# Expert results added to token rows by accumulating DMAs, in place of a result table that a last stage gathers

**Trace summary.** One profiled execution on the slowest core, in us unless ns is written; L12 is line 12 of the kernel. 1 busy time (PEld: TensorE's weight loads), 2 busy tenths in 40 slices (PEclk: granted clock), 3 DMA queues, 4 the chain that ended last, 5 costly groups with the idle time before them and its releaser, 6 DMA issues. The chain is left out here.

```text
span 6478.3 us, 85877 instructions
## 1 busy us (share of the span) xinstructions
PE 5417.6 (84%) x25755; PEld 4358.4 (67%) x25756; DVE 3405.5 (53%) x5592; ACT 2235.8 (35%) x3745; POOL 648.4 (10%) x643
## 2 busy tenths in 40 slices
PE   7699999667887869793589998999998988999970
PEld 2588988546665657673477876777776767877760
DVE  1554000256766754344355557766556586566557
ACT  1411111156766720121232335433334353233331
POOL 0000000011211100003110001110001010000004
PEclk8799999889999989886799999999999989999995
DMA  5212212246535433331364449655447596445348
GB/s 185 72 68 75 72 69 74 80 146 187 166 118 166 153 112 117 126 120 49 121 205 150 160 153 301 227 199 175 147 161 236 194 314 201 151 166 202 134 167 314
DMA packets 692346, 1009.53 MB, mean 156 GB/s; under 512 B 36417, under 2 KB 516910, under 8 KB 682196
## 3 DMA queue, kind: packets, MB, share of 16 engines
q1 hardware_dynamic: 610644, 733.47, 33.4%
q0 software_dynamic: 58208, 231.53, 11.1%
q10 hardware_dynamic: 23328, 42.48, 1.7%
HBM read 771.53 MB, written 235.81 MB: 155 GB/s over the span
## 5 line engine op out<-in xcount | busy, mean ns | idle before, releaser
L1830 DVE TENSOR_TENSOR x_wl<-x_raw,x_wh 128x2048 fp32r<-128x2048 f32 x444 | 1012.2, 2288 | 479.5 <-ACT x_wh L1749 479.5
L1994 PE MATMUL x_psb<-x_wh,x_xh 128*128 128x512 f32 x2592 | 1038.9, 401 | 17.0 <-issue 9.6
L1997 PE MATMUL x_psb<-x_wh,x_xl 128*128 128x512 f32 x2592 | 1019.7, 393 | 0.0
L1749 ACT CAST x_wh<-x_raw 128x2048 fp32r<-128x2048 f32 x444 | 839.1, 1909 | 506.7 <-PE x_psb L1997 352.0
L1996 PE MATMUL x_psb<-x_wl,x_xh 128*128 128x512 f32 x2268 | 893.5, 394 | 0.0
L1994 PE MATMUL x_psb<-x_wh,x_ah 128*128 128x512 f32 x1296 | 545.7, 421 | 103.9 <-DVE x_al L1856 102.9
L1994 PEld LDWEIGHTS x_psb<-x_wh,x_xh 128*128 128x128 f32 x2592 | 492.9, 190 | 123.8 <-issue 14.4
L1997 PEld LDWEIGHTS x_psb<-x_wh,x_xl 128*128 128x128 f32 x2592 | 492.2, 190 | 105.0
L1997 PE MATMUL x_psb<-x_wh,x_al 128*128 128x512 f32 x1296 | 528.4, 408 | 0.0
L1996 PEld LDWEIGHTS x_psb<-x_wl,x_xh 128*128 128x128 f32 x2268 | 432.8, 191 | 84.1
L955 DVE TENSOR_REDUCE t_mx<-t_pss 128x1 f32<-128x512 f32 (+3 forms) x640 | 381.0, 609 | 187.2 <-PE t_pss L1011 99.0
(11 more groups left out here) (314 smaller groups left out, 8878.3 us busy)
## 6 DMA issues: line engine op xcount, KB each, us to landing
x_raw<-in_w_gate_up SPq DMA_DIRECT2D x592, 512.0 KB, 5.3
x_raw<-in_w_down SPq DMA_DIRECT2D x296, 512.0 KB, 4.8
y_d<-t_blank SPq DMA_DIRECT2D x8, 12288.0 KB, 57.5
y_d<-x_y ACTq DMA_DIRECT2D x162, 256.0 KB, 5.0
x_brow<-in_b_gate_up POOLq DMA_DIRECT2D x37, 1024.0 KB, 5.8
zt_d<-j_z SPq DMA_DIRECT2D x144, 256.0 KB, 2.1
wm<-in_w_mod SPq DMA_DIRECT2D x12, 2048.0 KB, 7.9
j_raw<-in_w_in POOLq DMA_DIRECT2D x22, 1024.0 KB, 6.3
```

The costliest lines, as they stand in the source:

```text
L1749: nc.scalar.copy(wh[i % RAW][:, :, :], raw[:, i % RAW]).then_inc(whi, 1)
L1830: nc.vector.tensor_tensor(wl[i % RAW][:, :, :], raw[:, i % RAW], wh[i % RAW][:, :, :].bitcast(F32), ALU.subtract).then_inc(wlo, 1)
L1994: nc.tensor.matmul(out, still, wk, start=(k == 0), stop=False)
L1997: ins = nc.tensor.matmul(out, low[:, k, t], wk, start=False, stop=False)
```

**Old kernel.**

| what | us |
|---|---|
| time, median of 3 runs | 6478.9 (6478.0 to 6487.86) |
| the profiled execution, its time | 6480.37 |
| its span in the profile | 6478.3 |
| TensorE matmuls, busy | 5417.6 (84%) |
| VectorE, busy | 3405.5 (53%) |
| ScalarE, busy | 2235.8 (35%) |
| GpSimd, busy | 648.4 (10%) |
| first and last gather of combine, start | 6316.7 and 6454.1 |
| last result of the expert stage on VectorE, start | 6293.04 |

**Reference program.**

```python
def routed_experts(h, w_router, b_router, w_gate_up, b_gate_up, w_down, b_down):
    ...
    logits = (xt @ w_router).astype(jnp.float32) + b_router.astype(jnp.float32)
    top_v, top_i = lax.top_k(logits, TOP_K)
    probs = jax.nn.softmax(top_v, axis=-1)
    ...
    w_s = probs.reshape(-1)[order]
    group_sizes = jnp.bincount(eid, length=N_EXPERTS).astype(jnp.int32)
    xs = xt[tok_s]
    gu = lax.ragged_dot(xs, w_gate_up, group_sizes) + b_gate_up[eid_s]
    gate, up = gu[:, :D_FF], gu[:, D_FF:]
    gate = jnp.minimum(gate, SWIGLU_LIMIT)
    up = jnp.clip(up, -SWIGLU_LIMIT, SWIGLU_LIMIT)
    act = (up + 1.0) * (gate * jax.nn.sigmoid(SWIGLU_ALPHA * gate))
    y = lax.ragged_dot(act, w_down, group_sizes) + b_down[eid_s]
    out = jnp.zeros((T, D), y.dtype).at[tok_s].add(y * w_s[:, None].astype(y.dtype))
    ...
# in reference():
        x = x + gate_f * rms_norm(f, g_post_ffn[l])
```

**Change tried.** The token table holds pairs of token number and weight; a place without a token holds a number from 2048 on, so that it points to rows behind the real ones, and `u2_d` and the new tables have 512 such rows. The weight goes into the gated product and into the down bias, so that `y` is already weighted. GpSimd issues, for each tile and half, an indirect DMA that adds `y` to rows of one of two tables `f_d` (one for each half of the columns), zeroed during attention; for tiles without tokens it adds two rows. The numbers and weights in use are a copy `cur`, which GpSimd makes at the start of a slot, once the adds of the slot before have landed. Combine loads the sums with plain DMAs, four buffers deep, and its weighting and gathers are gone. `g.y_d` is gone.

```diff
-            rows = (SLOTS + 1) * SLOT // HEADS
+            for half in range(2):
+                sp.dma_start(g.f_d[half].rearrange("(p n) d -> p n d", p=P),
+                             blank[:, :].unsqueeze(1).to_broadcast([P, (T + SLOT) // P, BANK])).then_inc(filled, 16)
+            sp.dma_start(g.u2_d[T:, :].rearrange("(p n) (k d) -> p (n k) d", p=P, k=2),
+                         blank[:, :].unsqueeze(1).to_broadcast([P, SLOT // P * 2, BANK])).then_inc(filled, 16)
             with sp.Fori(0, HEADS) as h:
-                sp.dma_start(g.y_d[ds(h * rows, rows), :].rearrange("(p n) (k d) -> p (n k) d", p=P, k=2),
-                             blank[:, :].unsqueeze(1).to_broadcast([P, rows // P * 2, BANK])).then_inc(filled, 16)
...
-        zeros = sb("d_zeros", [P, (SLOTS + 1) * SLOT // P], I32)
+        unused = sb("d_unused", [SLOTS + 1, SLOT, 2], I32)
+        pair = sb("d_pair", [P, C, 2], I32)
...
-            nc.gpsimd.memset(zeros[:, :], 0).then_inc(cleared, 1)
+            link(nc.gpsimd.memset(unused[:, :, :], 0))
+            nc.gpsimd.iota(unused[:, :, 0], [[1, SLOT]], base=T, channel_multiplier=0).then_inc(cleared, 1)
...
-                                                 tokid[:, t:t + 1], None).then_inc(scattered, 16)
+                                                 pair[:, c, :], None).then_inc(scattered, 16)
...
+            link(nc.vector.tensor_copy(pair[:, :, 0].rearrange("p (t k) -> p t k", k=TOPK),
+                                       tokid[:, :].to_broadcast([P, NT, TOPK])))
+            link(nc.vector.tensor_copy(pair[:, :, 1].bitcast(F32).rearrange("p (t k) -> p t k", k=TOPK), g.prob[:, :, :]))
...
-        tok = sb("x_tok", [P, JT], I32)
+        tok = sb("x_tok", [P, JT, 2], I32)
+        cur = sb("x_cur", [P, JT, 2], I32)
...
+        weight = lambda j: cur[:, j, 1:2].bitcast(F32)
...
+            nc.gpsimd.memset(y[:, :, :], 0.0).then_inc(empty, 1)
+            pool.wait_ge(empty, 1)
...
             def body(s, n, after):
+                e = expert(pool, s + 1)
+                nc.gpsimd.tensor_copy(cur[:, :, :], tok[:, :, :]).then_inc(curready, 1)
+                pool.wait_ge(curready, s + 1)
+                pool.sem_inc(tokseen, 1)
                 with pool.If(after > 0):
-                    e = expert(pool, s + 1)
                     for j in range(JT):
                         pool.wait_ge(xin[j], s * 16 + 16)
                     pool.wait_ge(wlo, s * PIECES + (RAW + 4))
@@ -1736,14 +1747,37 @@
                     pool.wait_ge(dl, s * (3 * CH * JT) + 3 * CH * JT)
                     biases(e)
 
+
+                def add(c, j, rows=P):
+                    b = bank(c, j)
+                    nc.gpsimd.indirect_dma_start(g.f_d[c - CH], bass.IndirectOffsetOnAxis(ap=cur[0:rows, j, 0:1], axis=0),
+                                                 y[0:rows, b, :], None, compute_op=ALU.add).then_inc(stored[b], 16)
+
+                def out(c, j):
+                    pool.wait_ge(yout, s * (2 * JT) + (place(c - CH, j) + 1))
+                    pool.sem_inc(yseen, 1)
+                    add(c, j)
+
+                def skip(c, js):
+                    pool.sem_inc(yout, len(js))
+                    for j in js:
+                        add(c, j, 2)
+
+                for c in (CH, CH + 1):
+                    down_from_last(pool, n, c, out, skip)
+                with pool.If(after > 0):
                     pool.wait_ge(yread, s + 1)
                     down_bias(e)
+                for b in range(RING):
+                    pool.wait_ge(stored[b], s * (16 * len(visits[b])) + 16 * len(visits[b]))
+                pool.sem_inc(yseen, 1)
 
             slots(pool, body)
...
-                        act.sem_inc(yout, len(js))
-
-                def store(c, j):
-                    act.wait_ge(yout, s * (2 * JT) + (place(c - CH, j) + 1))
-                    half = c - CH
-                    nc.scalar.dma_start(yv[ds(s, 1), j, :, half * BANK:(half + 1) * BANK].rearrange("s p d -> p (s d)"),
-                                        y[:, bank(c, j), :]).then_inc(stored[bank(c, j)], 16)
 
                 def ahead(i):
...
-                    store(c, j)
...
-            for b in range(RING):
-                act.wait_ge(stored[b], 16 * len(visits[b]) * SLOTS + 16)
...
-                    nc.vector.tensor_tensor(sg[:, :], gu[:, b, 0, :], sg[:, :], ALU.mult).then_inc(dl, 1)
+                    if c == 0:
+                        dve.wait_ge(curready, s + 1)
+                    nc.vector.scalar_tensor_tensor(out=sg[:, :], in0=gu[:, b, 0, :], scalar=weight(j), in1=sg[:, :],
+                                                   op0=ALU.mult, op1=ALU.mult).then_inc(dl, 1)
...
                     if c == CH:
                         dve.wait_ge(bdin, s * 16 + 16)
-                    dve.wait_ge(stored[b], s * (16 * uses) + 16 * (nth + 1))
-                    nc.vector.tensor_tensor(y[:, b, :], psb[:, b, :], bd[:, half * BANK:(half + 1) * BANK],
-                                            ALU.add).then_inc(evac, 1)
+                    if nth:
+                        dve.wait_ge(stored[b], s * (16 * uses) + 16 * nth)
+                    nc.vector.scalar_tensor_tensor(out=y[:, b, :], in0=bd[:, half * BANK:(half + 1) * BANK],
+                                                   scalar=weight(j), in1=psb[:, b, :],
+                                                   op0=ALU.mult, op1=ALU.add).then_inc(evac, 1)
...
-                    else:
-                        for j in js:
-                            dve.sem_inc(stored[bank(c, j)], 16)
...
-        yg = sb("c_y", [P, 2, TOPK, D])
-        x1 = sb("c_x1", [P, 2, D])
+        R = 4
+        f = sb("c_f", [P, R, D])
+        x1 = sb("c_x1", [P, R, D])
         row = sb("c_row", [P, D])
-        f = sb("c_f", [P, 2, D])
         junk = sb("c_junk", [P, D])
-        res = sb("c_res", [P, 2, D])
-        rt = sb("c_rt", [P, 2, 1])
-        small, yin, xin, dl = sem("c_small"), [sem("c_y0"), sem("c_y1")], [sem("c_x0"), sem("c_x1")], sem("c_dl")
-        chain = sem("c_chain")
-        summed, sq, mean, root, done = sem("c_sum"), sem("c_sq"), sem("c_mean"), sem("c_root"), sem("c_done")
-        stored = [sem("c_s0"), sem("c_s1")]
+        rt = sb("c_rt", [P, R, 1])
+        small, fin, xin = sem("c_small"), [sem(f"c_f{i}") for i in range(R)], [sem(f"c_x{i}") for i in range(R)]
+        sq, mean, root, dl, done = sem("c_sq"), sem("c_mean"), sem("c_root"), sem("c_dl"), sem("c_done")
+        stored = [sem(f"c_s{i}") for i in range(R)]
         block = ctx.enter_context(nc.Block())
         od = out[0]
 
         @block.gpsimd
         def _(pool):
             for t in range(NT):
-                r = t % 2
-                if t >= 2:
-                    pool.wait_ge(summed, t - 1)
-                for k in range(TOPK):
-                    nc.gpsimd.indirect_dma_start(yg[:, r, k, :], None, g.y_d,
-                                                 bass.IndirectOffsetOnAxis(ap=g.pos[:, t * TOPK + k:t * TOPK + k + 1], axis=0)
-                                                 ).then_inc(yin[r], 16)
+                r = t % R
+                if t >= R:
+                    pool.wait_ge(stored[r], 16 * (t // R))
+                nc.gpsimd.dma_start(x1[:, r], g.x1_d[t * P:(t + 1) * P, :]).then_inc(xin[r], 16)
 
         @block.sync
         def _(sp):
             sp.dma_start(row[:, :], g.outgain_d[:, D:2 * D].to_broadcast([P, D])).then_inc(small, 16)
-
-            def load(t, r):
-                if not early(t, 2):
+            for t in range(NT + 2):
+                if t < NT:
+                    r = t % R
+                    if t >= R:
+                        sp.wait_ge(done, t - R + 1)
+                    for half in range(2):
+                        sp.dma_start(f[:, r, half * BANK:(half + 1) * BANK],
+                                     g.f_d[half][t * P:(t + 1) * P, :]).then_inc(fin[r], 16)
+                if t >= 2:
+                    r = (t - 2) % R
                     sp.wait_ge(done, t - 1)
-                sp.dma_start(x1[:, r], g.x1_d[ds(t * P, P), :]).then_inc(xin[r], 16)
-
-            def store(t, r):
-                sp.wait_ge(done, t + 1)
-                sp.dma_start(od[ds(t * P, P), :], res[:, r]).then_inc(stored[r], 16)
-
-            pipeline(sp, [(load, 0), (store, 1)], NT)
-            for r in range(2):
-                sp.wait_ge(stored[r], 8 * NT)
+                    sp.dma_start(od[(t - 2) * P:(t - 1) * P, :], x1[:, r]).then_inc(stored[r], 16)
+            for r in range(R):
+                sp.wait_ge(stored[r], 16 * NT // R)
 
         @block.scalar
         def _(act):
             nc.scalar.preload_act_table(ACT.Sqrt)
-            def body(t, r):
-                act.wait_ge(summed, t + 1)
-                if not early(t, 1):
+            for t in range(NT):
+                r = t % R
+                act.wait_ge(fin[r], 32 * (t // R + 1))
+                if t:
```

(68 more changed lines are left out.)

**Predicted.** Combine was taken as bound by DMA (95% busy), the expert stage by TensorE (94% busy). 6479 less 78 for combine plus 41 for boundaries and empty tiles gave 6442 us, 8 times in 10 between 6385 and 6520.

**Outcome.** Change in run time: +3.7%.

The changed kernel takes 6718.3 us (6713.2 to 6734.1, 4 runs) against 6480.3 us before: a ratio of 1.0367, 95% interval 1.0347 to 1.0386. It is slower by about 240 us, where 38 us less was forecast.

The account below looks back on a forecast made before the run.

Parts of the forecast that it names:

- The gain of combine: Combine, bound by DMA at 342 GB/s: halved traffic would cut it from 162 us to about 84, 78 less.
- The length of the chain: Slot boundary: last result, add, landing, copy of `cur`, then first gated product, some 11 us instead of 4.5; VectorE stalls some 6.
- that TensorE absorbs most of it, 1 us a boundary: Expert stage: TensorE runs two tiles ahead, so each of 36 boundaries costs 0 to 3 us, likeliest 1, 36 us.
- The adds for empty tiles: Expert stage: adds for empty tiles delay short slots a little more, about 5 us in all.
- The way to the other side: Expert stage: adds of 12 us or more stall TensorE 3 to 4 us a boundary, 126 lost, 6527 us; slower: chance 0.24.
- That the weighting costs nothing: Expert stage: the weighting rides on instructions that already exist, so it adds no time.
- The smaller fills during attention: Attention: smaller fills of tables were counted as nothing.
- ScalarE's freedom from the stores: Expert stage: ScalarE no longer issuing stores was counted as nothing.

**Why the prediction was wrong.**

6442 us were forecast, within 6385 to 6520; 6718.3 us came. The gain was judged about right and the cost at a seventh of its size.

**The main cause.** The expert stage, from its first down result to its last, became 306.5 us longer (3040.0 to 3346.5) because waits for adds to land came to stand on TensorE's path at two places. The weights that VectorE needs for the first gated product of a slot were copied together with the token numbers, and that copy waits until all adds of the slot before have landed. And VectorE may write a result only when earlier adds from the same buffer have landed, of which some, for empty tiles, were issued just ahead. With the weights in a copy of their own, made before the landing, the kernel took 6500.4 us; with the empty adds of the second down chunk only issued earlier, 6615.8 us; with both, 6390.1 us, 328 us less than 6718.3 and less than the kernel before, though all 296 adds were still made.

**The gain of combine: right, somewhat too high.** 84 us were forecast, 78 less. It takes 94.2 us from its first load of results instead of 161.6, 67.4 less. The half of the traffic was right. The sum took the 342 GB/s of the old gathers, but the new combine reached 294 in its middle and 271 over its whole length.

**The length of the chain: nearly right.** From the last result of a slot to the first gated product of the next, with add, landing and copy of `cur` between them, about 11 us were estimated. One boundary of the changed kernel, read start to start, has 13.0 (6523.23 to 6536.21), with 11.2 from the start of the add's issue to the copy; this add took 2.85 us to issue and 8.5 to land, where 1 and 8 were put. 6 us of stall on VectorE were forecast for each boundary; the trace has 254.8 us over 36, 7.1 us each.

**The step that failed: that TensorE absorbs most of it, 1 us a boundary.** I set the chain against the moment at which VectorE evacuated the third gate/up tile of the next slot, 13 us after the last result. But TensorE needs the first tile's gated product when it starts the third tile. In the boundary of the kernel before from which those 13 us were read, it started it at 6230.85, 6.3 us after the last result (6224.54), and the product had been ready for only 0.95 us. With the forecast's own 11 us to the start of that product, and 0.9 us more until it is complete, that leaves a stall of about 5.6 us a boundary, an estimate from this one boundary. In the boundary after the change TensorE had issued its second tile's last matmul at 6532.18 and started the third at 6537.21. Its waits for `x_hid`, the gated product, rose by 132.3 us, 3.7 us for each of 36 boundaries, and cutting the chain gave back 218 us, 6.1 each. The slack was counted to the wrong event.

**The adds for empty tiles: a mis-sized term.** 5 us were put on them; moving them gave 102.5 us. An indirect add of two rows keeps GpSimd for 1.3 us, nearly as long as one of 128 (1.55), and in a one-tile slot three of them are issued between the two results. VectorE waited 209.9 us for buffers and TensorE 66.2 us behind it, and its waits for the split token rows of the next slot rose by 14.4 us.

**The clock: a missing term.** The sum priced waits alone. After stalls of 5.39 and 4.64 us in one boundary TensorE started its matmuls 0.43 us apart, for some 6 and 3 us, and then 0.23 again, so each of the two was followed by a slower stretch. The stage's granted clock fell from 0.97 to 0.93 and its matmuls took 88.7 us more, beside 218.4 us more of standing still. When both waits were gone the clock was 0.97 again. The Trainium skill, in "TensorE: Matmul & The Clock Gate" (Part 1: The HAM clock gate), says that this gate has only two settings, 1.2 and 2.4 GHz; the trace agrees, with matmuls of 512 columns 0.43 and 0.23 us apart.

**The way to the other side: right in kind, wrong in its condition.** It was tied to an add of 12 us or more. The adds landed in 5.8 us at the median (9.8 at most), and the kernel was slower all the same, since it is a chain of result, issue, landing and copy that counts. Overwriting the rows instead of adding to them, which leaves out the sum over a token's experts, took 118.6 us off while those waits stood, and 35 us once they were gone: the addition matters mostly by making the chains longer.

**Weights and ScalarE.** That the weighting costs nothing did not quite hold for VectorE: the instruction that multiplies the gate by its sigmoid takes 484 ns instead of 425 and that which makes a result 745 instead of 687, and in the expert stage VectorE is busy for 1906.4 us instead of 1878.3. No cost to the kernel's time shows from it, as with both waits out the stage was shorter than before. The smaller fills during attention were worth nothing, as forecast: the first down result came at 3253.0 and 3253.1 us. ScalarE's freedom from the stores was counted as nothing. With both waits out the expert stage was 24.6 us shorter than before; making ScalarE wait for the results again cost 11 us (6401.0 against 6390.1), which is within the intervals, so where the 24.6 us come from is not settled.

What the fix may not do is drop the wait of the adds for those of the slot before. The Trainium skill, in "DMA: Bandwidth & Descriptors" (Rules for kernel authors), says that an accumulating DMA reads its target and writes it later, and that a write in between is lost; tokens recur from expert to expert. No run here shows this. The wait stayed in every kernel measured.

**What to carry to other kernels.**

When a DMA's landing must guard one thing (here the order of adds to the same rows), let nothing else hang on the same wait: data that the next block needs at once, as the weights here, belongs in a buffer of its own. Count slack up to the first instruction of the bottleneck engine that needs the datum, not to a later event of the engine that frees a buffer, and add to each new stall the slower matmuls after it. Filler DMAs that only keep a count even should be issued before the real ones, where the issuing engine is idle.

**What the runs showed of the hardware.**

GpSimd stood still while VectorE ran a long two-operand instruction. In the kernel with both edits (weights in a copy of their own, empty adds issued early) a copy of the weights, 128x4, took 0.19 us with VectorE idle and 2.05 us beside it, and ended at 6206.40, as VectorE's instruction did (6204.08 + 2.29 = 6206.37). GpSimd:

```profile
6204.35 2.05 POOL L1770 COPY x_wt<-x_tok 128x4 int32<-128x4 int32 x1
...
6273.23 0.19 POOL L1770 COPY x_wt<-x_tok 128x4 int32<-128x4 int32 x1 [3.16 <-DVE x_mark L1936]
```

The other 35 copies made beside such a split took 2.03 to 2.07 us. VectorE:

```profile
6204.08 2.29 DVE L1868 TENSOR_TENSOR x_wl<-x_raw,x_wh 128x2048 fp32r<-128x2048 f32 x1
```

The adds showed it too: in the boundary of the changed kernel the last add took 2.85 us to issue, beside a split of weights that ran from 6523.91 to 6526.20, where at the end of the stage, without one, it took 1.56. So these GpSimd steps were 1.3 and 1.9 us longer than alone, and one of them stood on the critical chain. The Trainium skill, in "SBUF — State Buffer" (SBUF: two separate sides), says that the two engines share a port pair under an exclusive lock, which a VectorE instruction with two SBUF inputs takes against a GpSimd one that reads SBUF; the copy agrees to 0.03 us.

The issue cost of an indirect DMA hardly depended on its rows (1.3 us for two, 1.55 for 128) but did on the addition: 1570 ns at the median of all 296 with it and 983 without.
